# Column strips for the square sums, clears ahead of the barrier, and substitution for the last RWKV level

**Trace summary.** The page is one execution under the profiler, slowest core; times in us unless marked ns, Lnnn a source line. Parts: engine busy times, 40 slices in busy tenths (PEclk is TensorE's granted clock), DMA queues, the critical chain, the costliest instruction groups (busy, mean ns, idle before and its releaser), DMA issues.

```text
span 1539.3 us, 29282 instructions
## 1 busy us (share of the span) xinstructions
PE 1399.3 (91%) x11755; PEld 1242.7 (81%) x11755; DVE 781.9 (51%) x1645; ACT 462.6 (30%) x890; POOL 77.4 (5%) x77
## 2 busy tenths in 40 slices
PE   5899888789997999999969998878999989999997
PEld 3699765679964999999948996556999579999996
DVE  3462577766666345122454418687666573532123
ACT  1433446523302211111243334572432122111102
POOL 1000230000000100000000004200000001000000
PEclk9999988799998999999979998878999989999998
DMA  9833362311113499998462333632110326999951
GB/s 311 298 110 96 110 227 63 112 27 30 49 40 112 111 298 296 293 294 291 165 219 85 117 119 113 213 112 40 25 52 4 109 66 211 292 295 296 295 173 42
DMA packets 200053, 238.99 MB, mean 155 GB/s; under 512 B 36116, under 2 KB 160744, under 8 KB 199736
## 3 DMA queue, kind: packets, MB, share of 16 engines
q1 hardware_dynamic: 196736, 228.35, 46.8%
q0 software_dynamic: 1664, 7.63, 1.6%
q10 hardware_dynamic: 1512, 1.08, 0.3%
HBM read 232.96 MB, written 6.44 MB: 156 GB/s over the span
## 4 chain that ended last, share of the span: by engine, by line
PE 77%; DVE 12%; DMA 4%; issue 3%; ACT 3%; SPq 1%; ACTq 0%; POOLq 0%; DVEq 0%; POOL 0%
PE ps L750 61%; PE ps L754 5%; PE ps L756 4%; PE ps L755 4%; PE ps L762 2%; DMA ring<-in_w_in 1%; ACT ar_a L2099 1%; DMA ring<-in_ada_w 1%; DVE sml L1662 1%; DVE h_t L1617 1%; DMA h_t<-inverse_blocks 1%; ACT ar_a_r L2099 1%; DVE y_t L1789 1%; DVE y_t L1786 1%; SPq L599 1%
## 5 line engine op out<-in xcount | busy, mean ns | idle before, releaser
L750 PE MATMUL ps<-h_t,ring 128*128 128x128 f32 x2688 | 310.1, 277 | 5.0 <-ACT h_t L2099 5.0
L750 PEld LDWEIGHTS ps<-h_t,ring 128*128 128x128 f32 x2688 | 306.6, 194 | 5.4 <-issue 5.4
L750 PE MATMUL ps<-y_t,ring 128*128 128x128 f32 (+1 forms) x1600 | 242.2, 309 | 0.4
L750 PEld LDWEIGHTS ps<-y_t,ring 128*128 128x128 f32 x1600 | 201.2, 192 | 34.6 <-issue 1.8
L2099 ACT ACTIVATE ar_a<-ps 128x384 f32<-128x384 f32 (+3 forms) x198 | 79.9, 452 | 483.4 <-PE ps L750 398.1
L2035 DVE TENSOR_TENSOR ar_a<-ps,ar_a 128x256 f32<-128x256 f32 x42 | 17.8, 425 | 248.0 <-ACT ar_a L2099 248.0
L756 PE MATMUL ps<-ar_a_r,ring_r 128*128 128x384 f32 x368 | 124.2, 337 | 0.0
L750 PE MATMUL ps<-h_t,ar_a 128*128 128x128 f32 x720 | 92.3, 286 | 11.0 <-DVE h_t L1760 11.0
L750 PEld LDWEIGHTS ps<-h_t,ar_a 128*128 128x128 f32 x720 | 88.4, 201 | 13.2 <-DVE h_t L1760 12.2
L754 PE MATMUL ps<-ar_a_r,y_t_r 128*128 128x384 f32 x280 | 95.2, 340 | 2.9 <-PE ps L756 2.4
L755 PE MATMUL ps<-ar_a_r,y_t_r 128*128 128x384 f32 x280 | 93.6, 334 | 0.0
(11 more groups left out here) (330 smaller groups left out, 2132.7 us busy)
## 6 DMA issues: line engine op xcount, KB each, us to landing
ring<-in_moe_w SPq DMA_DIRECT2D x126, 1024.0 KB, 5.6
ring<-in_ada_w SPq DMA_DIRECT2D x48, 1024.0 KB, 6.2
ring<-in_w_in SPq DMA_DIRECT2D x24, 1024.0 KB, 7.1
ring<-in_w_out SPq DMA_DIRECT2D x8, 1024.0 KB, 5.8
h_t<-inverse_blocks SPq DMA_DIRECT2D x12, 384.0 KB, 4.4
inverse_blocks<-zeros POOLq DMA_DIRECT2D x1, 2322.0 KB, 13.2
cst<-shape_constants POOLq DMA_DIRECT2D x1, 1539.0 KB, 6.9
out<-ar_a POOLq DMA_DIRECT2D x3, 512.0 KB, 2.9
```

The costliest lines, as they stand in the source:

```text
L750: return pe.matmul(out, lhsT, rhs, start=start, stop=stop)
```

**Old kernel.**

| what | before |
|---|---|
| median of 3 runs | 1547.35 us (1542.58 to 1548.9) |
| profiled execution, its time | 1541.31 us |
| its span, granted clock | 1539.3 us, 0.941 |
| TensorE matmul busy | 1399.3 us (91%), x11755 |
| VectorE busy | 781.9 us (51%) |
| ScalarE busy | 462.6 us (30%) |
| chain that ended last | TensorE 77%, VectorE 12%, DMA 4% |
| 0 to 40 us (start of layer 1): PE busy, clock, DMA share | 22.42 us, 0.91, 0.99 |
| 350 to 434 us (most of layer 1's RWKV tiles) | 82.73 us, 1.00, 0.14 |
| 1110 to 1195 us (the same in layer 2) | 83.73 us, 1.00, 0.09 |
| 560 to 775 us (layer 1's experts) | 209.51 us, 1.00, 0.81 |
| 775 to 800 us (start of layer 2) | 16.83 us, 0.77, 0.69 |

**Reference program.**

```python
def rmsnorm(x, g, eps=NORM_EPS):
    xf = x.astype(F32)
    y = xf * lax.rsqrt(jnp.mean(xf * xf, axis=-1, keepdims=True) + eps)
    return (y * g.astype(F32)).astype(x.dtype)
...
    def step(S, inp):                      # rwkv_scan: 6 heads of 64, two directions
        r_t, w_t, k_t, v_t, kk_t, kka_t = inp
        sa = jnp.einsum('bhvk,bhk->bhv', S, kk_t)
        S = (S * w_t[:, :, None, :] - sa[..., None] * kka_t[:, :, None, :]
             + v_t[..., None] * k_t[:, :, None, :])
        return S, jnp.einsum('bhvk,bhk->bhv', S, r_t)
...
def trunk_layer(x, cond, lp, layer, pos, ssd_init, rwkv_init, ctx_k, ctx_v):
    mod = (jax.nn.silu(cond) @ lp['ada_w'] + lp['ada_b']).reshape(-1, 1, 6 * D_MODEL)
    sh1, sc1, g1, sh2, sc2, g2 = jnp.split(mod, 6, axis=-1)
    h = rmsnorm(x, lp['norm1_g']) * (1.0 + sc1) + sh1
    ...                                    # w_in, SSD, RWKV and attention branches, w_out
    x = x + g1 * (jnp.concatenate([y_ssd, y_rwkv, y_att], axis=-1) @ lp['w_out'])
    h = rmsnorm(x, lp['norm2_g']) * (1.0 + sc2) + sh2
    x = x + g2 * hier_moe(h, lp)
```

**Patch.** The square sums of both norms go into four strips of 32 columns of ones, chunk c into strip c mod 4; ScalarE copies the bank to SBUF, and a second product with ones, `tot1` or `tot2`, adds the 128 partitions. As every sum then stands 32 times, the scale is 1/(32 D). In the first norm `tot1` stands behind the second group of modulation products. Level 6 of the RWKV inverse is left out: with the two 64x64 diagonal blocks of the inverse, the first half is solved (`ua`), its coupling into the second half is added to the right side (`ub`), and the second half is solved (`uc`), each with a VectorE operation behind it. `ua` stands ahead of the products with state and values, `ub` and `uc` behind them. At the barrier, the semaphores of `over_early` are cleared before the wait for the engines instead of after it.

```diff
...
@@ -221,18 +221,18 @@
         for d in range(2):
             jobs += [(f"{n}{s}{2 * d + h}", "a") for n in ("L2", "M1", "M2") for h in range(2)]
         jobs += part(2, KD) if s == 0 else []
-        for lv in range(4, 7):
+        for lv in (4, 5):
             jobs += [(f"W{s}{lv}{g}", "v") for g in range(4)]
             if lv == 5 and s > 0 and view == "emptied":
                 jobs += last(s - 1)
             for g in range(4):
-                jobs += ([(f"X{s}{lv}{g}", "a")] if lv < 6 else []) + ([(f"T{s}{lv}{g}", "a")] if lv > 4 else [])
+                jobs += [(f"{'XT'[lv - 4]}{s}{lv}{g}", "a")]
             if lv == 4 and s == 0:
                 jobs += [("on0", "a"), ("on1", "a")]
             if lv == 5 and s == 1:
                 jobs += [("rfin0", "a"), ("rfin1", "a")]
-        jobs += [(f"rh{s}{g}", "v") for g in range(4)] + (last(s) if view == "claimed" else [])
-        jobs += [(f"u{s}{g}", "v") for g in range(4)] + (lt(s + 1) if s < 2 else [])
+        jobs += [(f"rh{s}{g}", "v") for g in range(4)] + [(f"ua{s}{g}", "v") for g in range(4)] + (last(s) if view == "claimed" else [])
+        jobs += [(f"{n}{s}{g}", "v") for n in ("ub", "uc") for g in range(4)] + (lt(s + 1) if s < 2 else [])
         if view == "full" or (view == "emptied" and s == 2):
             jobs += last(s)
     early = lambda m: [(f"out{m}", "v")] if view == "claimed" else []
...
@@ -476,7 +476,9 @@
                                       "pad_zero", "y_zero", "hg_v")
         kept = ("par_in", "bc_in", "init_in", "wsmall_in", "xin_in", "tok_done", "passed")
         till_experts = [S[n] for n in names if n not in in_experts + kept]
-        till_end = [S[n] for n in names if n in in_experts]
+        at_barrier = before_layers + ("v_chain", "a_chain", "ys_hi")
+        over_early = [S[n] for n in names if n in in_experts and n not in at_barrier]
+        till_end = [S[n] for n in at_barrier]
         ring_full = [ctx.enter_context(nc.semaphore(f"ring_full{i}")) for i in range(RING)]
         ring_free = ctx.enter_context(nc.semaphore("ring_free"))
         engine_done = ctx.enter_context(nc.semaphore("engine_done"))
...
@@ -728,6 +730,10 @@
                 g.wait_ge(S["place_ready"], 1)
                 for s in till_experts:
                     g.sem_clear(s)
+                g.wait_ge(S["bank_full"], table["un0"].n + 1)
+                g.wait_ge(S["emptied_v"], table["yt51"].count)
+                for s in over_early:
+                    g.sem_clear(s)
                 clear(l + 1, till_end)
             for t in range(TT):
                 g.wait_ge(S["tok_done"], 2 * t + 2)
@@ -815,16 +821,27 @@
                     if q < ADA_GROUPS:
                         ada_rows(q, q > ADA_EARLY)
 
+                def square_sums(name, ready, sq, owed):
+
+                    b = claim(name)
+                    for c in range(KD):
+                        pe.wait_ge(S[ready], c + 1)
+                        m = 32 * (c % 4)
+                        i = mm(b[m:m + 32, 0:NT], ones[:, 0:32], sq[:, c, :], c < 4, c >= 4)
+                        if owed and c == 0:
+                            used(i)
+                    full(i)
+
+                def total(name, strips):
+
+                    pe.wait_ge(S["emptied_a"], table[strips].count)
+                    b = claim(name)
+                    full(mm(b[:, 0:NT], ones, rs[:, :]))
+
                 ada_rows(0)
-
-                b = claim("sum1")
-                for c in range(KD):
-                    pe.wait_ge(S["stats_sq"], c + 1)
-                    i = mm(b[:, 0:NT], ones, sq8[:, c, :], c == 0, c == KD - 1)
-                    if c == 0:
-                        used(i)
-                full(i)
+                square_sums("sum1", "stats_sq", sq8, True)
                 ada_rows(1)
+                total("tot1", "sum1")
                 ada_rows(2, True)
 
                 pe.wait_ge(S["par_in"], l * (16 * 23) + 16 * 23)
...
@@ -1149,14 +1166,12 @@
                             pe.wait_ge(S["emptied_v"], table[f"W{s}{lv}{g4}"].count)
                             if lv == 5:
                                 pe.wait_ge(S["xt_ready"], 4 * s + g4 + 1)
-                            elif lv == 6:
-                                pe.wait_ge(S["emptied_a"], table[f"T{s}5{g4}"].count)
-                            if lv < 6:
+                            if lv == 4:
                                 b = claim(f"X{s}{lv}{g4}")
                                 for j in range(NJ):
                                     i = mm(b[:, P * j:P * j + P], m_xt[:, g4, j, :], m_nw[:, g4, j, :])
                                 full(i)
-                            if lv > 4:
+                            if lv == 5:
                                 b = claim(f"T{s}{lv}{g4}")
                                 for j in range(NJ):
                                     i = mm(b[:, P * j:P * j + P], m_nw[:, g4, j, :], m_xt[:, g4, j, :])
@@ -1192,6 +1207,17 @@
                         pe.wait_ge(S["l2_masked"], 4 * s + g4 + 1)
                         for j in range(NJ):
                             i = mm(rhb[g4][:, 64 * j:64 * j + 64], m_l2[:, g4, j, :], vt(g4 // 2, 2 * j + g4 % 2), s == 0 and j == 0, j == NJ - 1)
+                        full(i)
+
+                    early = lambda g4: half[g4 // 2]
+                    late = lambda g4: half[1 - g4 // 2]
+                    pe.wait_ge(S["emptied_a"], table[f"T{s}53"].count)
+                    for g4 in range(4):
+                        pe.wait_ge(S["emptied_v"], table[f"rh{s}{g4}"].count)
+                        r = early(g4)
+                        b = claim(f"ua{s}{g4}")
+                        for j in range(NJ):
+                            i = mm(b[r, 64 * j:64 * j + 64], m_xt[r, g4, j, r], rhs_b[r, g4, j, :])
                         full(i)
 
                     ryb = [claim(f"ry{s}{d}") for d in range(2)]
@@ -1214,18 +1240,25 @@
                             for par_ in range(2):
                                 mm(ryb[d][half[par_], P * j:P * j + P], vt(d, 2 * j + par_), m_m2[:, 2 * d + par_, j, :], s == 0 and j == 0, False)
 
-                    pe.wait_ge(S["emptied_a"], table[f"T{s}63"].count)
                     for g4 in range(4):
-                        pe.wait_ge(S["emptied_v"], table[f"rh{s}{g4}"].count)
-                        b = claim(f"u{s}{g4}")
+                        pe.wait_ge(S["emptied_v"], table[f"ua{s}{g4}"].count)
+                        r, q = early(g4), late(g4)
+                        b = claim(f"ub{s}{g4}")
                         for j in range(NJ):
-                            i = mm(b[:, 64 * j:64 * j + 64], m_xt[:, g4, j, :], rhs_b[:, g4, j, :])
+                            i = mm(b[q, 64 * j:64 * j + 64], m_lt[r, g4, j, q], nu_b[r, g4, j, :])
+                        full(i)
+                    for g4 in range(4):
+                        pe.wait_ge(S["emptied_v"], table[f"ub{s}{g4}"].count)
+                        q = late(g4)
+                        b = claim(f"uc{s}{g4}")
+                        for j in range(NJ):
+                            i = mm(b[q, 64 * j:64 * j + 64], m_xt[q, g4, j, q], rhs_b[q, g4, j, :])
                         full(i)
                     if s < 2:
                         for d in range(2):
                             row_halves("LT", s + 1, d, f_be, f_al)
                     for d in range(2):
-                        pe.wait_ge(S["emptied_v"], table[f"u{s}{2 * d + 1}"].count)
+                        pe.wait_ge(S["emptied_v"], table[f"uc{s}{2 * d + 1}"].count)
                         pe.wait_ge(S["m1_masked"], 4 * s + 2 * d + 2)
                         for j in range(NJ):
                             for par_ in range(2):
@@ -1286,11 +1319,8 @@
                 pe.wait_ge(S["bank_full"], table[f"out{KD - 1}"].n + 1)
                 pe.sem_inc(ring_free, 4)
 
-                b = claim("sum2")
-                for c in range(KD):
-                    pe.wait_ge(S["x2_ready"], c + 1)
-                    i = mm(b[:, 0:NT], ones, sq2[:, c, :], c == 0, c == KD - 1)
-                full(i)
+                square_sums("sum2", "x2_ready", sq2, False)
+                total("tot2", "sum2")
 
                 b = claim("rtr")
                 for c in range(KD):
...
@@ -1874,13 +1904,21 @@
                         masked(s, "L2", m_l2, g4, "l2_masked")
                     for g4 in range(4):
                         masked(s, "M2", m_m2, g4, "m2_masked")
+                    for g4 in range(4):
                         b = filled(f"rh{s}{g4}")
                         go(v.tensor_copy(rhs_b[:, g4], b[:, 0:192].rearrange("p (i v) -> p i v", i=3)), "emptied_v")
                     for g4 in range(4):
                         masked(s, "M1", m_m1, g4, "m1_masked")
-                    for g4 in range(4):
-                        b = filled(f"u{s}{g4}")
```

(31 more changed lines are left out.)

**Estimate beforehand.** The prediction took TensorE to bound the kernel where the change acts. Savings of 19 + 3 + 3.5 + 0.7, 26 us off 1547.35 us, gave 1521 us, with 1511 to 1534 us 8 times in 10.

**Effect.** The kernel now needs 2.7% less time.

| what | before | after |
|---|---|---|
| median | 1546.29 us (4 runs, 1542.58 to 1548.9) | 1503.78 us (4 runs, 1501.23 to 1507.25) |
| ratio, 95% interval | | 0.9728 (0.9699 to 0.9757) |
| profiled span, granted clock | 1539.3 us, 0.941 | 1498.4 us, 0.943 |
| TensorE matmul busy | 1399.3 us, x11755 | 1342.2 us, x11619 |
| VectorE busy | 781.9 us, x1645 | 781.9 us, x1669 |

A forecast was written before the change was run, and what follows sets the result against it.

The forecast's parts named there:

- RWKV term: In six RWKV tiles, three substitution sets replace level 6 and `u`: 3.2 us saved per tile after waits, 19 us.
- Second norm: Square sums of each layer's second norm: strips side by side end sooner, 1.6 us less per layer, 3 us in all.
- First norm of layer 2: Square sums of layer 2's first norm: strips and total leave about 3 of 6.56 us, 3.5 us less.
- First norm of layer 1: Square sums of layer 1's first norm: DMA queues are busy 0.99 of the stretch, so no gain.
- Barrier: Eight semaphore clears of 44 ns at each of two barriers: 0.7 us saved.
- The way to a slower kernel: RWKV tiles: gaps between short dependent products lower TensorE's clock, costing about 50 us, ending near 1571 us; slower 0.03.

**Why the prediction was wrong.**

**The main cause of the outcome.** The kernel became 42.5 us faster because every RWKV tile lost three sets of 128x128 products and their copies, not two: W and T of level 6, and X of level 5. X of level 5 had one reader, W of level 6, and goes with it. In a tile at full clock the change took 41.27 us down to 35.25 us. With the X products alone put back into the changed kernel the same tile took 37.85 us, and with them alone left out of the kernel before it took 38.67 us: 2.60 us either way, 15.6 us over six tiles if each is like this one. The whole kernel with X put back took 1517.01 us, about 14 us more than the changed kernel by the ratios. The RWKV part of the change without the norms and the clears took 1512.86 us where the kernel before took 1543.14 us, 27 to 39 us less, where 19 us were forecast; the norms and the clears without the RWKV part took 1539.2 us, 1.5 to 8.6 us less, where 7 us were. So the excess over the forecast lies in the RWKV tiles.

**The step that failed.** The forecast priced what goes from a tile as 5.52 us for level 6 and 2.89 us for `u`. It took both from one stretch of the timeline and did not ask who else fed that stretch. X of level 5 stands ahead of that stretch, was read by level 6 alone, and was put at nothing. The diff showed it: X was issued at `lv < 6` before and at `lv == 4` after. The term was 2.60 us per tile too small, 15.6 us over six tiles. From the first level-4 mask to the group norm, over both layers, the kernel took 13.0 us more with X put back and 17.4 us less with X left out of the kernel before, and 42.5 us less the forecast's 26 us is 16.5 us. That these nearly agree is in part luck. Those two stretches shrank by 39.3 us in all, 20 us more than the 19 us forecast for them, and 6.0 us came back between the first norm of layer 2 and its RWKV tiles. X is 13 to 17 us of the 20 us; what is left belongs to the rest of the RWKV term and to the clock at the start of the stretches.

**The rest of the RWKV term held.** Three substitution sets at 1.4 us each, less 1 us for new waits, were forecast to leave 3.2 us per tile. Without X the measured value is 3.42 us in the tile at full clock, 38.67 less 35.25 us. The sets take 1.0 to 1.6 us each, and TensorE's idle time in the tile grew by 0.77 us, from 0.64 to 1.41 us, most of it a wait of 0.72 us for the state scaling that level 6 had covered.

**Second norm: right.** Strips and total were forecast to save 1.6 us per layer; the way from the first product to the logarithm went from 5.51 to 3.95 us, 1.56 us less. The last squares and the round trip through ScalarE keep it from giving more.

**First norm of layer 2: right in size, and part of it is the clock.** The forecast was 3.5 us; 6.56 us of products became 1.47 us of strips and 0.91 us of total, 4.18 us less. But the 6.56 us stood at a granted clock of 0.82 and the 1.47 us at 1.00. At full clock, in the second norm, sixteen records of 384 columns took 5.40 us one after the other; against that the strips and the total save 3.0 us. In four strips the sixteen records took 1.47 us, 3.7 times less. The Trainium skill, TensorE: Matmul & The Clock Gate, section Part 3: Packing small matmuls, says that products in different tiles of the array run at the same time, and gives 2.38 times for three column strips; this case's trace, with 3.7 times for four, agrees.

**First norm of layer 1: not contradicted.** Nothing was forecast, as DMA is busy 0.99 of the first 40 us. The first chunk of the norm's output h came later, at 31.8 us instead of 26.9 us, as the total stands behind the second group of modulation products, and the first level-4 mask of layer 1 came at 323.0 us after 321.8 us. With no edit ahead of that mask the kernel before without X had it at 329.7 us, so one trace of each cannot show a gain or loss of a few us here.

**Barrier: right in size.** The forecast was 0.7 us for two barriers, as eight clears of 44 ns move ahead of each; VectorE's idle time at the middle barrier went from 4.43 to 4.09 us, TensorE's at the last one from 2.37 to 1.80 us.

**The way to a slower kernel.** The forecast named a lower granted clock in the RWKV tiles, at 50 us. In the changed kernel's trace those stretches keep 0.98 and 0.99. With the RWKV part alone, one tile of one profiled execution ran at 0.67 for 15.5 us, and the tile took 39.98 instead of 35.25 us: a fall of the clock in a tile does occur and cost 4.7 us, far less than priced. That the 0.72 us wait triggers it is not shown, as the same wait stands at full clock in the same tile of that execution's layer 1 and of both layers of the changed kernel.

**What to carry to other kernels.**

When a change removes a step, follow each of its inputs back to the producer and ask whether that producer has another reader; what falls dead behind the step belongs to the sum, and the diff shows it as a loop bound or condition that moved. Price a removed step also by the count of records per stage, before against after, since that count can be worked out from the code. Where the clock moves the rest of the program by several microseconds, read a small change from one repeated stretch at full clock instead of from the whole time.

**What the hardware showed that was not expected.**

The same code took different times as the granted clock fell. From the last h of layer 2's first norm to its first level-4 mask the six profiled kernels took 284.2 to 290.2 us with no edit in that stretch. The kernel before had the shortest of them, at a clock of 0.83 over the last 125 us, and the changed one the longest, at 0.80. That is the main reason why the two traces differ by only 40.9 us, though two RWKV stretches, two second norms and the way from layer 1's experts to layer 2's first norm lost 46.8 us together. Whether it is chance is open: the three kernels with the edits of norms and barrier took 289.3 to 290.2 us here, the three without them 284.2 to 286.4 us, and no run tells whether those edits bring on the lower clock. They need not: in layer 1 the kernel before took 291.6 us for the same stretch, and 300.6 us with X of level 5 left out, which touches nothing ahead of the RWKV tiles.

The clock also fell once inside dense work: 0.67 over 15.5 us, after 10.00 us of 10 us busy at 1.00, with one gap of 0.72 us near the start. The first 3.0 us of the 15.5 us, with the gap, were still at 1.00; the next 10.1 us, in which TensorE was never idle, were at 0.55. Products of 128x64 took 4.57 us there for 24 instead of 2.89 us. The Trainium skill, TensorE: Matmul & The Clock Gate, section What's actually happening, says that the gate follows how busy the array has been of late, and that a kernel can come out differently from run to run. The 15 runs of the kernel before, 1538.8 to 1550.79 us at mean clocks of 0.937 to 0.944, agree with the second; a fall with a gap of 0.72 us in otherwise full work is more than this trace can explain.
